# Whole pieces in place of half pieces for the narrow last chunk of the dense feed-forwards

## What was changed

In a chunk whose eight row tiles fit one slot (256 columns: 8 x 256 = 2048), gate and up are one piece each. Chunks of 512 columns, and those of 512 and 384 of the experts, keep half pieces.

```diff
+def rows_in_piece(cols):
+
+    return KT if KT * cols <= SLOT else KT // 2
+
+
 def plan_ffn(net, tag, weights, chunks):
...
             wv = w.rearrange("(k p) n -> p k n", p=P)
-            for h in range(2):
-                order.append((c, name, ((tag, name, c, h), wv[:, 4 * h:4 * h + 4, :], 4, cn)))
+            kn = rows_in_piece(cn)
+            for h in range(KT // kn):
+                order.append((c, name, ((tag, name, c, h), wv[:, kn * h:kn * h + kn, :], kn, cn)))
...
         if c == 0 and name == "gate":
             pe.wait_ge(*pe.at(*need[m]))
+        kn = rows_in_piece(cn)
         for k in range(KT):
-            w = net.weights(pe, (tag, name, c, k // 4))
-            mm = net.product(pe, net.ps[:, bank, 0:cn], pick(net.xT_halves, k, m), at_k(w, k % 4), k == 0, k == KT - 1)
-            if m == MT - 1 and k == 3:
-                mm.then_inc(*pe.mark("weights_read", ("used", (tag, name, c, 0))))
-        more = [("used", (tag, name, c, 1))] if m == MT - 1 else []
+            w = net.weights(pe, (tag, name, c, k // kn))
+            mm = net.product(pe, net.ps[:, bank, 0:cn], pick(net.xT_halves, k, m), at_k(w, k % kn), k == 0, k == KT - 1)
+            if m == MT - 1 and k % kn == kn - 1 and k != KT - 1:
+                mm.then_inc(*pe.mark("weights_read", ("used", (tag, name, c, k // kn))))
+        more = [("used", (tag, name, c, KT // kn - 1))] if m == MT - 1 else []
         mm.then_inc(*net.full(pe, bank, (tag, name, c, m), *more))
```

## The computation

```python
D_MODEL, SEQ = 1024, 256
D_FF = FFN_DIM = 2816

def swiglu(x, w_gate, w_up, w_down):
    return (jax.nn.silu(x @ w_gate) * (x @ w_up)) @ w_down
```

## Baseline

| what | before |
|---|---|
| time, median of three runs (lowest to highest) | 3205.55 us (3201.37 to 3206.96) |
| the profiled execution's own span | 3206.3 us |
| TensorE busy with matmuls | 2995.8 us, 93% |
| VectorE, ScalarE busy | 1495.7 us, 47%; 1029.0 us, 32% |
| DMA queue q1, share of 16 engines | 44.3% |
| matmuls of line 351 waiting for line 463 of VectorE, whole span | 40.6 us, 22 times |
| the same, one wait in the end of each of the five dense feed-forwards | 2.3, 2.4, 2.2, 2.4 and 2.4 us |

### One profiled run, no edit

One profiled execution on the slowest core, in us unless ns is written; L12 is line 12 of the kernel. 1 busy time (PEld: TensorE's weight loads), 2 busy tenths in 40 slices (PEclk: granted clock), 3 DMA queues, 4 the chain that ended last, 5 costly groups with the idle time before them and its releaser, 6 DMA issues.

```text
span 3206.3 us, 35492 instructions
## 1 busy us (share of the span) xinstructions
PE 2995.8 (93%) x15416; PEld 2224.0 (69%) x15416; DVE 1495.7 (47%) x1747; ACT 1029.0 (32%) x1204; POOL 124.1 (4%) x109
## 2 busy tenths in 40 slices
PE   7996999999998999988799999987999999999999
PEld 6774566878885668844474588554647888888887
DVE  3555325455455235435553444257435444445444
ACT  3433123343343233302201443131014334434333
POOL 0001000000011000000020000001100000000000
PEclk9998999999999999989899999988999999999999
DMA  7542244556541445533314454432243555555554
GB/s 260 190 146 78 79 158 160 181 184 219 182 152 66 152 144 197 181 120 112 116 36 146 131 197 158 156 111 90 67 146 122 187 175 186 190 171 187 186 178 138
DMA packets 226584, 483.76 MB, mean 151 GB/s; under 512 B 11678, under 2 KB 45086, under 8 KB 225982
## 3 DMA queue, kind: packets, MB, share of 16 engines
q1 hardware_dynamic: 226048, 477.83, 44.3%
q10 hardware_dynamic: 380, 3.66, 0.4%
HBM read 476.75 MB, written 2.95 MB: 150 GB/s over the span
## 4 chain that ended last, share of the span: by engine, by line
PE 83%; DVE 9%; DMA 4%; ACT 2%; issue 1%; SPq 0%; POOL 0%; ACTq 0%; DVEq 0%; POOLq 0%
PE psum L354 20%; PE psum L351 18%; PE psum L353 17%; PE psum L352 17%; PE psum L1894 2%; PE psum L715 2%; PE psum L690 1%; PE psum L472 1%; DMA weight_ring<-in_moe_wd 1%; PE psum L1980 1%; PE psum L557 1%; PE psum L700 1%; ACT weight_high_halves L340 1%; DVE stage_area_halves L463 1%; DMA weight_ring<-in_ffn_w_gate 1%
## 5 line engine op out<-in xcount | busy, mean ns | idle before, releaser
L346 DVE TENSOR_TENSOR weight_ring_low_halves<-weight_ring,weight_high_halves 128x2048 fp32r<-128x2048 f32 (+1 forms) x346 | 741.7, 2151 | 881.7 <-ACT weight_high_halves L340 881.7
L351 PE MATMUL psum<-weight_high_halves,stage_area_halves 128*128 128x512 f32 (+2 forms) x2616 | 1007.4, 385 | 50.7 <-DVE stage_area_halves L463 36.0
L353 PE MATMUL psum<-weight_high_halves,stage_area_halves 128*128 128x512 f32 (+2 forms) x2616 | 997.6, 381 | 0.0
L352 PE MATMUL psum<-weight_ring_low_halves,stage_area_halves 128*128 128x512 f32 (+2 forms) x2616 | 996.5, 381 | 0.0
L340 ACT ACTIVATE weight_high_halves<-weight_ring 128x2048 fp32r<-128x2048 f32 (+1 forms) x346 | 622.7, 1806 | 798.9 <-PE psum L353 374.0
L354 PE MATMUL psum<-weight_ring,stage_area 128*128 128x512 f32 (+2 forms) x1600 | 668.0, 578 | 9.2 <-issue 6.6
L351 PEld LDWEIGHTS psum<-weight_high_halves,stage_area_halves 128*128 128x128 f32 x2616 | 494.7, 189 | 150.4 <-DVE stage_area_halves L463 26.3
L353 PEld LDWEIGHTS psum<-weight_high_halves,stage_area_halves 128*128 128x128 f32 x2616 | 494.2, 189 | 98.4
L352 PEld LDWEIGHTS psum<-weight_ring_low_halves,stage_area_halves 128*128 128x128 f32 x2616 | 494.5, 189 | 92.8
L354 PEld LDWEIGHTS psum<-weight_ring,stage_area 128*128 128x128 f32 x1600 | 302.2, 191 | 358.4 <-issue 353.4
L453 ACT ACTIVATE stage_area<-psum 128x512 f32<-128x512 f32 (+3 forms) x138 | 76.4, 561 | 699.5 <-PE psum L354 360.0
(11 more groups left out here) (225 smaller groups left out, 1905.0 us busy)
## 6 DMA issues: line engine op xcount, KB each, us to landing
weight_ring<-in_ffn_w_down SPq DMA_DIRECT2D x44, 1024.0 KB, 5.0
weight_ring<-in_ffn_w_gate SPq DMA_DIRECT2D x40, 1024.0 KB, 5.2
weight_ring<-in_ffn_w_up SPq DMA_DIRECT2D x40, 1024.0 KB, 5.1
weight_ring<-in_moe_wd SPq DMA_DIRECT2D x40, 1024.0 KB, 5.0
weight_ring<-in_w_in SPq DMA_DIRECT2D x36, 1024.0 KB, 5.0
weight_ring<-in_moe_wg SPq DMA_DIRECT2D x32, 1024.0 KB, 5.4
weight_ring<-in_moe_wu SPq DMA_DIRECT2D x32, 1024.0 KB, 5.3
weight_ring<-in_mem_w_kv SPq DMA_DIRECT2D x16, 1024.0 KB, 5.1
```

The source lines that it names most:

```text
L346: v.raw.tensor_tensor(self.low_half(name), self.in_slot(name), self.high_half(name), ALU.subtract).then_inc(*v.mark("low_halves", ("halves ...
L351: pe.raw.matmul(out, a[1], w[0], start=start, stop=False)
L352: pe.raw.matmul(out, a[0], w[1], start=False, stop=False)
L353: return pe.raw.matmul(out, a[0], w[0], start=False, stop=stop)
```

## Measured

New time over old: 0.9953, so close to no change.

The changed kernel took 3190.81 us (median of four, 3185.58 to 3191.50) against 3206.26 us for the kernel before (median of four): a ratio of 0.9953, 95% interval 0.9939 to 0.9967, or 15.4 us less. A second set of runs gave 0.9958 (0.9945 to 0.9970), 3188.66 against 3202.96 us.

The account below looks back on a forecast made before the run. TensorE was taken to bound the kernel, waiting once in each dense feed-forward; five waits shorter by 1.36 us give 6.8 us less, so 3198.7 us was predicted, range 3194.5 to 3203.0.

Parts of the forecast that it names:

- What bounds the place: Dense feed-forward ends: TensorE waits 2.36 us for turned rows that VectorE makes only after subtracting the late second down piece.
- The size of the wait: Turned rows start at 679.2 us against 680.58; TensorE resumes about 1.36 us earlier, 1.0 us of wait stays.
- 5 x 1.36 = 6.8 us, and what follows shifts with it: Five dense feed-forwards with the same wait within 0.2 us each save 1.36 us, and later work moves earlier.
- The way to the other side: Whole gate piece late for the last chunk's first gate product: 3.7 us more, 3209 us; chance of slower 0.04.

## Afterwards

### Why the predicted gain was less than half of the measured one

**What bounds the place: right.** It was said that TensorE waits in the end of each dense feed-forward because VectorE, in order, subtracts the late second down piece before it makes the turned rows that TensorE needs. With that load held back in the changed kernel, and with it those behind it, the wait was 2.3 to 2.4 us again and the time 1.0008 (0.9998 to 1.0018) of the kernel before. With half pieces kept and only VectorE's order changed, so that the first turned rows come ahead of that subtraction, the waits fell to 0.87 to 1.07 us and the kernel took 3180.40 us, ratio 0.9939 (0.9923 to 0.9955). The Trainium skill, PSUM — Partial Sum Buffer, section Engine vs sequencer instructions, states that the queues of ScalarE and VectorE are strictly first in, first out. The trace of the kernel before agrees: VectorE started the turned rows at 680.50 us, 2.55 us after it had started the subtraction at 677.95, though ScalarE had begun to copy their source at 678.57.

**The size of the wait: right.** It was put at 1.36 us less in each of five ends, 6.8 us; the waits fell from 2.2 to 2.4 us to 1.07 us, and their sum from 40.6 to 34.3 us, 6.3 us less. The forecast set 679.2 us against 680.58 for the start of the turned rows, whose row has 680.50; the slip is 0.08 us a feed-forward and changes nothing.

**The step that failed: "5 x 1.36 = 6.8 us, and what follows shifts with it".** The forecast held that a shorter wait only moves the work behind it, and so put the clock's part at nothing, with no reason given. What follows did not only shift, it ran faster. After idling 2.3 to 2.4 us in the kernel before, TensorE's granted clock fell to 0.50 (1.2 GHz) behind three of the five waits in one trace and behind four in another, and the matmuls of 512 columns started 0.43 us apart in place of 0.23. After 1.07 us of idling it fell behind none of the ten waits of two traces. Where the same matmuls of the two kernels are set side by side, the stretches at the waits gave 5.7 us, and one behind a wait of 1.83 us, which both kernels have, 1.4 us more: 7.1 us. Filling the wait with 16 matmuls that nothing reads, with the real work resuming as late as before, kept the clock up behind all five and gained 6.1 us (ratio 0.9981, 0.9963 to 0.9998). So the main cause of the gain of 15.4 us is the earlier second down piece, through two terms of like size: 6.3 us of shorter waits and 5.7 to 7.1 us of matmuls that no longer run at half the clock.

The Trainium skill, TensorE: Matmul & The Clock Gate, section HAM oscillation, prices such time at half of what is spent at the low clock. The trace is near it: 17.0 us at the low clock behind the ends cost 7.1 us, 0.42 of it.

The prediction read the timeline of the second feed-forward, took the other four as alike by their waits, and stopped at the matmul that ends the wait. In that trace the second and the third end were those with the clock at 1.00; the first, at 203 to 206.5 us, had 0.51. The page, in 40 slices of 80 us, hides a low stretch of three or four microseconds, and its clock row had an 8 in five slices where two were counted.

**The way to the other side: not seen.** The whole gate piece, split in one go, was feared to come late. It was split by 653.4 us in the second feed-forward, some 9 us before its first product, and no wait on it arose.

**What stays open.** 2 to 4 us of the difference, most of it at the low clock in the attention of the third layer, and why the kernel with VectorE's order alone was some 8 us below the changed one (3180.40 against 3188.66 us; the ratios, 0.9939 and 0.9958, are nearer and their intervals overlap). The low clock in the attention stretches varies by 10 us between traces of one kernel, so a single trace can't tell.

### What to carry to other kernels

Price an idle time of TensorE with what stands behind it: read the granted clock in stretches of 2 to 3 us from each wait's end on, for every instance of the stage and not for one, and add somewhat under half of the low time to the wait (0.42 of it here). Where a short product waits behind a long weight copy on an engine that works in order, look first at the order; here one reordering did what a change of the ring's pieces did. A larger piece in a ring is worth what its freed slots let start earlier, and nothing where no wait hangs on that load.

### What the runs showed of the hardware

TensorE's granted clock fell from 1.00 to 0.50 at waits of 2.26 to 2.43 us in the feed-forwards' ends, in some executions and not in others (3 of 5, 4 of 5 and 3 of 5 waits in three traces), and at none of 15 waits of 0.87 to 1.07 us. Over all seven traces it also fell behind five of the 98 waits of 1.62 to 1.83 us for the same line of VectorE, as in the second trace of the kernel before:

```profile
711.96 0.56 PE L351 MATMUL psum<-weight_high_halves,stage_area_halves 128*128 128x512 f32 x1 [1.67 <-DVE stage_area_halves L463]
712.20:715.60 3.40, 3.40 (x9) 2.62 (x9) 2.79 (x2) 3.40 (x4) 0.00 (x0) 0.50 0.00 0
```

The length of a wait does not settle it: behind one of 2.25 to 2.29 us that all kernels have near 430 us the clock fell in all seven traces, the changed kernel's too, and behind one of 2.25 to 2.41 us near 1110 us in one of seven. The drop can come late, or during the wait: behind the first wait of the kernel before, which ended at 202.44 us, the matmuls slowed at 203 us, and in the fourth wait, which ended at 1360.85 us, the clock was at 0.50 from 1360.2 us on. Matmuls without a purpose, 2.15 us of them in a wait, kept the clock up behind all five.
